# Six matmuls of a k block in another order: token half outside, operand pair inside

## The diff under test

In `slab` the two innermost loops trade places. The set of matmuls, their operands and their accumulation flags stay the same; three in a row now write one bank, then three the other.

```diff
-                    for w, o in ((wh, high), (wh, low_), (wl, high)):
-                        for b, t0 in halves:
+                    for b, t0 in halves:
+                        for w, o in ((wh, high), (wh, low_), (wl, high)):
                             wide = high is sum_h
                             n = WIDE if wide and b == 0 else TH
                             out = mm(ps[:, 2 * a + b, 0:n], w[:, s, k, :],
                                      o[:, k, b, 0:n] if wide else o[:, k0 + k, t0:t0 + TH],
                                      start=(first and k == 0 and w is wh and o is high),
                                      stop=(last and k == kb - 1 and w is wl))
```

## What the kernel has to compute

```python
qkv = x @ w_qkv + b_qkv                          # 1024 -> 1536
y = o.reshape(B, T, N_HEADS * HEAD_DIM) @ w_o + b_o
r = xr @ w_rkv[0]; k = xk @ w_rkv[1]; v = xv @ w_rkv[2]
...
y = ((o + bonus) * g).astype(x.dtype) @ w_o
def swiglu(x, w_gu, w_down):                     # after either layer, D_FF = 2816
    gu = x @ w_gu
    return (jax.nn.silu(gu[..., :D_FF]) * gu[..., D_FF:]) @ w_down
```

## The kernel as it stood

| | |
|---|---|
| time, median of 3 runs | 1758.12 us (1754.55 to 1760.3) |
| span of the profiled execution | 1750.8 us |
| TensorE matmul busy | 1627.8 us, 93%, 19544 matmuls |
| weight loads busy | 1510.5 us, 86%, 19544 loads |
| VectorE, ScalarE, GpSimd busy | 52%, 36%, 35% |
| matmuls of line 801, one operand pair | 2112 by the attention, gate, up, r, k, v activations; 704 by the hidden activations; 128 by the last RWKV output |

### One profiled run, no edit

How to read it: one execution, slowest core, us unless ns; L and a number is a source line. 1 busy time by engine, 2 the same in 40 slices (tenths; PEclk the granted TensorE clock), 3 DMA queues, 4 the chain that set the end, 5 groups by cost and what they waited for, 6 DMA issues and landing times.

```text
span 1750.8 us, 45045 instructions
## 1 busy us (share of the span) xinstructions
PE 1627.8 (93%) x19544; PEld 1510.5 (86%) x19544; DVE 911.6 (52%) x1207; ACT 632.5 (36%) x1065; POOL 614.4 (35%) x322
## 2 busy tenths in 40 slices
PE   6989999999999986999978888889999999999997
PEld 6976999999999986888957666667799999999996
DVE  2156675666543237633266555653476666653324
ACT  3267343323321125233354554543343323322212
POOL 3335434344443331223432222320334434443330
PEclk9999999999999997999978998998999999999999
DMA  6610232222232323312211111110422222233221
GB/s 193 193 34 25 73 118 84 84 80 76 84 91 86 91 69 82 115 50 73 63 25 34 28 36 30 34 26 17 130 82 73 84 84 83 74 88 100 83 66 54
DMA packets 285349, 131.14 MB, mean 75 GB/s; under 512 B 98363, under 2 KB 282220, under 8 KB 285044
## 3 DMA queue, kind: packets, MB, share of 16 engines
q1 hardware_dynamic: 280834, 121.67, 25.1%
q10 hardware_dynamic: 4370, 7.34, 1.2%
HBM read 116.86 MB, written 12.64 MB: 74 GB/s over the span
## 4 chain that ended last, share of the span: by engine, by line
PE 81%; issue 7%; DVE 6%; ACT 4%; POOL 2%; DMA 0%; SPq 0%; DVEq 0%; POOLq 0%; ACTq 0%
PE ps L801 62%; PE ps L1148 2%; PE ps L1138 2%; POOL wl L634 1%; PE ps L1102 1%; ACT S L1733 1%; PE ps L1261 1%; PE ps L1056 1%; DVE xl_all L2160 1%; PE ps L1286 1%; DVE mf L2417 1%; PE ps L1184 1%; PE ps L1240 1%; PE ps L1066 1%; DVE lnw L2138 1%
## 5 line engine op out<-in xcount | busy, mean ns | idle before, releaser
L634 POOL TENSOR_TENSOR wl<-raw,wh 128x1024 fp32r<-128x1024 f32 (+1 forms) x172 | 480.2, 2793 | 781.9 <-ACT wh L1534 781.9
L801 PE MATMUL ps<-xh_all,wh 128*128 128x290 f32 (+1 forms) x2112 | 463.2, 301 | 28.3 <-DVE xl_all L2236 14.2
L801 PE MATMUL ps<-xh_all,wl 128*128 128x290 f32 (+1 forms) x2112 | 457.9, 298 | 0.0
L801 PE MATMUL ps<-xl_all,wh 128*128 128x290 f32 (+1 forms) x2112 | 456.7, 297 | 0.0
L1534 ACT CAST wh<-raw 128x1024 fp32r<-128x1024 f32 (+1 forms) x172 | 191.0, 1111 | 585.1 <-PE ps L801 576.9
L801 PEld LDWEIGHTS ps<-xh_all,wh 128*128 128x128 f32 x2112 | 344.7, 191 | 40.0 <-issue 16.6
L801 PEld LDWEIGHTS ps<-xl_all,wh 128*128 128x128 f32 x2112 | 343.7, 191 | 0.0
L801 PEld LDWEIGHTS ps<-xh_all,wl 128*128 128x128 f32 x2112 | 343.0, 191 | 0.0
L801 PE MATMUL ps<-hh,wh 128*128 128x288 f32 x704 | 148.2, 292 | 0.0
L801 PE MATMUL ps<-hl,wh 128*128 128x288 f32 x704 | 148.2, 292 | 0.0
L801 PE MATMUL ps<-hh,wl 128*128 128x288 f32 x704 | 148.2, 292 | 0.0
(11 more groups left out here) (384 smaller groups left out, 2263.6 us busy)
## 6 DMA issues: line engine op xcount, KB each, us to landing
raw<-in_ffn_w_gu SPq DMA_DIRECT2D x88, 512.0 KB, 3.7
raw<-in_ffn_w_down SPq DMA_DIRECT2D x32, 704.0 KB, 4.3
raw<-in_rwkv_w_rkv SPq DMA_DIRECT2D x24, 512.0 KB, 3.5
raw<-in_attn_w_qkv SPq DMA_DIRECT2D x24, 256.0 KB, 3.5
raw<-in_attn_w_o SPq DMA_DIRECT2D x32, 128.0 KB, 2.8
raw<-in_rwkv_w_o SPq DMA_DIRECT2D x8, 512.0 KB, 4.0
spread<-table ACTq DMA_DIRECT2D x1, 3072.0 KB, 14.7
x_kept<-x SPq DMA_DIRECT2D x1, 2304.0 KB, 8.8
```

Of the source, the lines that this page charges most:

```text
L634: nc.gpsimd.tensor_tensor(wl[:, s, 0:ph.kb, :], raw[:, s, 0:ph.kb, :], wh[:, s, 0:ph.kb, :].bitcast(F32), ALU.subtract).then_inc(raw_free, 1)
L801: out = mm(ps[:, 2 * a + b, 0:n], w[:, s, k, :], o[:, k, b, 0:n] if wide else o[:, k0 + k, t0:t0 + TH], start=(first and k == 0 and w is w ...
```

## A guess before measuring

The prediction took TensorE's own stream of matmuls as the limit. Its sum was 8,832 x 0 ns, so the time stayed about 1,757 us, with a range of 1,742 to 1,774 us and a chance of 0.52 for within 0.3%.

## On the chip

About level: a run takes 0.41% more time than it did.

The kernel after takes 1761.72 us (median of 18 runs, 1757.76 to 1771.03) against 1754.49 us before (18 runs, 1749.78 to 1760.3): a ratio of 1.0041, 95% interval 1.0029 to 1.0053, so it is slower by 0.4%. The profiled spans are 1757.4 and 1750.8 us, 6.6 us apart. Both have 45045 instructions, among them 8,832 matmuls of the changed line.

The account below looks back on a forecast made before the run.

Parts of the forecast that it names:

- TensorE's stream as the limit: At the changed line, TensorE's own matmul stream sets the time: 62% of the span by the chain of waits.
- The price of the reordering, 8,832 x 0 ns: All 8,832 matmuls keep weight load, columns and operands; only their order moves, at 0 ns each.
- Banks as what matters: In a k block the bank changes twice, not six times; possible gain 6 to 12 us, possible loss 12 us.
- the hope: If a bank change costs 1 to 2 ns, fewer changes give back 6 to 12 us; faster by over 0.3%: chance 0.24.
- the rival: Matmuls adding to columns just written wait some 2 ns: 12 us, 1,769 us; slower by over 0.3%: chance 0.24.
- One price for all products: Every dense product's matmuls get 0 ns; 10 to 16 ns above 120 ns is weight swap, bank change or operand start.
- 1 ns in each matmul is 0.5%: Sensitivity of the changed line's spacing: 1 ns more or less in each matmul is 8.8 us, 0.5%.

## Looking back

### Why the prediction of no change was wrong

The main cause: in the down products the new order streams three activation slices in a row that begin at the same column of a row (0 0 0 288 288 288), where the old one alternated (0 288 0 288 0 288). With that, TensorE's matmuls there start 133.3 ns apart in place of 130.0 ns. For 2,112 matmuls that is 7.0 us; the profiled spans differ by 6.6 us in all. With the new order in every product but the two down products the kernel took 1754.34 us against 1753.38 us, ratio 1.0003 (0.9988 to 1.0017), and the down products were back at 137.2 us each. The measured 1761.72 us lies inside the stated 1,742 to 1,774 us, but that range spans a gain as well as a loss, and bears out no mechanism.

- **TensorE's stream as the limit: right.** The prediction took the pace of the changed line's matmuls to set the time, with unchanged waits. The waits of that line for other engines are 29.6 us before and 29.0 us after, and its slower pace in the down products, 7.0 us, accounts for the loss.
- **The price of the reordering, 8,832 x 0 ns: the step that failed.** The prediction noted that the moving operand changes with every matmul "as before" and gave that no price. It changes in another way, and in the down products that cost 3.3 ns a matmul. With the old and new sequence of weights, of banks and of activation slices in all eight combinations, the four with the old activations were at 130.0 ns and the four with the new ones at 133.3 ns.
- **Banks as what matters: wrong.** Both the hope (fewer changes of bank) and the rival that made it slower (adding to columns just written) were about banks. Three matmuls in a row into one bank, with the activations in the old order, ran at 130.0 ns, twice, so no run shows the 2 ns that the rival put on them. The rival's 1,769 us was on the right side of no change for a wrong reason. The weights, whose value now changes four times in a k block, not twice, cost nothing either.
- **One price for all products: wrong.** The change of pace differs from product to product: 130.0 to 133.3 ns in the down products, 131.6 to 133.2 ns in the steady slabs of the k product, 134.7 to 134.4 ns in the gate and up products, which became faster by 0.6 us of 288.3 us each. The attention projections, the r, k and v products together and the last projection stayed within 0.5 us each. The profile before had shown that the same loop runs at 136 ns in one product (134.7 over whole slabs) and 130 in another; the prediction put both down to overhead and didn't ask what set it. The 130 ns of the down products was a faster rhythm that could be lost.
- **"1 ns in each matmul is 0.5%": right**, and it is the size of the whole matter: 3.3 ns in a quarter of the matmuls make 0.4%.

Three things go beyond the order as such. First, it isn't that three matmuls read one half: with the low slices moved by 32 columns, so that no two matmuls in a row begin at the same column, the same sequence of tiles, each slice still mostly in its half, ran at 130.0 ns through a whole down product. Second, the distance is not a function of the order alone. With one output slab of eight in the new order, the slab ahead of it ran at 130.0 ns and the six behind it, in the old order again, at 133.3 ns to the end of the product. Third, not every pace is lost for good. Slabs in which all slices began at one column, and slabs in which they alternated between columns 0 and 256 (1024 bytes), ran at 131.7 ns, and went back to it each time although every slab between them ran at 133.3 ns.

What in TensorE or in its reads of the buffer makes these rhythms isn't shown. That three equal starts in a row are what loses the fast one is the nearest reading, but not a rule: one start throughout gave 131.7 ns, not 133.3, and after a slab at 130.0 ns alternating starts at columns 0 and 280 ran at 133.3 ns. Whether the column as such counts, or the address that goes with it, wasn't separated. And it is open why the other products don't have the fast rhythm. The new order stood at 132.9 to 133.4 ns in the steady slabs of every product of 288 columns; the old one varied from product to product, from 130.0 to 137.6 ns. In the last RWKV projection the old order alternates the same two columns, and its matmuls are 133.2 ns apart before and 133.3 after.

The Trainium skill, page "TensorE: Matmul & The Clock Gate", section "Back-to-back issue gap", gives N / 2.4 + 2.5 ns for a matmul by itself; for 288 columns that makes an estimate of 122.5 ns. The traces here differ: 130.0, 131.7 and 133.3 ns for the same size at a granted clock of 1.00. The same section of the Trainium skill says that in a stream the spacing comes from loads and matmuls together; the measured distances above 122.5 ns don't contradict that, but no run here separates the load's part.

### What to carry to other kernels

A dense stream of matmuls can run at one of several steady distances (here 130.0 to 137.6 ns for 288 columns), so measure the distance from the starts, product by product, before pricing a reordering at zero. When loops around matmuls trade places, look at the sequence of moving slices and where in the row each begins; here that counted, while the banks written and the sequence of weights did not. Test orders one to a product: a short piece in another order (132 matmuls) changed the pace of the 792 behind it.

### What was unexpected of the hardware

The same code can take another rhythm, even where the code ahead of it is the same too. The attention output projection had the old order in the kernel before and in six of the seven experiments, which differ from it in the later down products alone. From first to last start it took 51.2 us before and in one of them, 50.5 us in three and 52.9 us in two: 133.3, 131.7 and 137.6 ns from matmul to matmul in its steady slabs. Within the v product of the kernel before, slabs of equal code and size are at 131.6 and at 137.6 ns, and the same slab is at 137.6 ns in all seven kernels with the old order there. Such a spread is some 0.1% of the time. Runs of one kernel lie up to 0.6% apart; whether rhythm is part of that wasn't measured.
